# Normalisation two tiles ahead, early carried sums and first weights loaded a stage ahead, in a one-layer streaming encoder

### What is the reference?

```python
def layer(x, w, past):
    x = x + 0.5 * swiglu(rms_norm(x, w['ffn1_norm']), w['ffn1_w_gate'], w['ffn1_w_up'], w['ffn1_w_down'])
    h = rms_norm(x, w['mix_norm'])
    (qa, ka, va, qi, ki, wi, qb, kb, vb, zb, bb, ab, gate_a, gate_b) = split_columns(h @ w['w_in'])
    ...
    # oa: sparse attention over the 256 best keys by an indexer; ob: gated delta rule in chunks
    ya = oa.reshape(b, t, WIDTH_A) @ w['w_branch_a']
    yb = ob @ w['w_branch_b']
    merged = jax.nn.sigmoid(gate_a) * ya + jax.nn.sigmoid(gate_b) * yb
    x = x + merged @ w['w_out']
    x = x + 0.5 * swiglu(rms_norm(x, w['ffn2_norm']), w['ffn2_w_gate'], w['ffn2_w_up'], w['ffn2_w_down'])
    return x, ...
```

### What was edited?

In `NormTurn`, squares and roots run two tiles ahead. VectorE takes the mean of tile 0 between the first and second pair of carried adds, scales tile t+1 before it keeps the low part of tile t, and adds the carried products by a list, `ADDS_BEFORE`, earlier than before; TensorE turns the first tile one product later. In feed-forward 2, six and not twelve turned halves stand ahead of the first gate product (ten of them are turned among the carried products), and the first gate and up weights are split after tiles 2 and 3, in feed-forward 1 after tiles 0 and 1 (before: both after tile 0). In the small projections, the cast of their weights moves from ahead of the norm to behind its first tile. The first weight block of the turned projections is loaded during the small projections, that of the big projections at the head of the indexer scores, into one buffer that lives across these stages. To make room, the seven planes of masks of the delta rule are loaded in that stage and not in the small projections.

```diff
     def scalar(self, act, tile_ready, after_tile=None):
         self.nc.scalar.preload_act_table(ACT.Sqrt)
-        tile_ready(0)
-        self.square(0)
-        self.take_root(act, 0)
+        for t in range(2):
+            tile_ready(t)
+            self.square(t)
+            self.take_root(act, t)
         for t in range(NT):
-            if t + 1 < NT:
-                tile_ready(t + 1)
-                self.square(t + 1)
             self.keep_hi(act, 2 * t)
-            if t + 1 < NT:
-                self.take_root(act, t + 1)
+            if t + 2 < NT:
+                tile_ready(t + 2)
+                self.square(t + 2)
             self.keep_hi(act, 2 * t + 1)
+            if t + 2 < NT:
+                self.take_root(act, t + 2)
...
         if pending:
             pending.add(dve, 0)
+        self.take_mean(dve, 0)
+        if pending:
             pending.add(dve, 1)
-        self.take_mean(dve, 0)
+            pending.add(dve, 2)
         self.norm(dve, 0)
+        self.take_mean(dve, 1)
         for t in range(NT):
-            if pending and t + 2 < NT:
-                pending.add(dve, t + 2)
-            if t + 1 < NT:
-                self.take_mean(dve, t + 1)
-            self.keep_lo(dve, 2 * t)
+            if pending:
+                for ahead in ADDS_BEFORE[t]:
+                    pending.add(dve, ahead)
             if t + 1 < NT:
                 self.norm(dve, t + 1)
+            self.keep_lo(dve, 2 * t)
             self.keep_lo(dve, 2 * t + 1)
+            if t + 2 < NT:
+                self.take_mean(dve, t + 2)
...
-TURNS_IN_PENDING = {2: 0, 4: 1, 5: 2, 7: 3, 8: 4}
+TURNS_IN_PENDING = {3: 0, 5: 1, 6: 2, 7: 3, 8: 4}
+
+ADDS_BEFORE = [(3,), (4, 5), (6,), (7, 8)] + [()] * (NT - 4)
...
+        GATE_AFTER = 0 if start else 2
...
             def after_tile(t):
-                if t == 0:
-                    split_gate_up(0, 0)
+                if t == GATE_AFTER:
+                    split_gate(0, 0)
+                if t == GATE_AFTER + 1:
+                    split_up(0, 0)
...
-                while at < (2 * PER if pending else PER):
+                while at < PER:
                     norm.turn(pe, at)
                     at += 1
...
+def load_turned(eng, raw, w_in, n, landed):
+    w = w_in.rearrange("(k p) c -> p k c", p=P)
+    for i, c in enumerate(TURNED[n]):
+        eng.dma_start(raw[:, :, i * HD:(i + 1) * HD], w[:, :, c:c + HD]).then_inc(landed, 16)
...
-            sp.dma_start(const.rest[:], const_in[:, 0:IDENT, :]).then_inc(const_kept, 16)
+            sp.dma_start(const.rest[:], const_in[:, 0:LEVEL, :]).then_inc(const_kept, 16)
+            load_turned(sp, next_raw, w_in, 0, next_in)
...
             def after_tile(t):
+                if t == 0:
+                    act.wait_ge(w_raw, 16 * len(spans))
+                    nc.scalar.copy(w_hi[:], raw[:]).then_inc(w_split_hi, 1)
                 if t >= LAG:
                     keep(t - LAG)
-            act.wait_ge(w_raw, 16 * len(spans))
-            nc.scalar.copy(w_hi[:], raw[:]).then_inc(w_split_hi, 1)
             norm.scalar(act, tile_ready, after_tile)
...
         @block.sync
         def _(sp):
+            sp.dma_start(next_raw[:], next_w).then_inc(next_in, 16)
             for b in range(BATCH_S):
...
             load(0, 0)
+            sp.dma_start(masks[:], masks_in).then_inc(masks_kept, 16)
             load(1, 1)
...
             spread_g(0)
+            pool.wait_ge(masks_kept, 16)
             in_steps(pool, front, 0, NTP)
```

More of the change, by code:

```diff
@@ L385, in _, with split_gate @@
         def _(act):
-            def split_gate_up(n, q):
+            def split_gate(n, q):
                 if not known(n, 2):
@@ L390, in split_gate_up, with split_up @@
                 nc.scalar.copy(g_hi[:, q], raw_g[:]).then_inc(gu_hi, 1)
+            def split_up(n, q):
                 act.wait_ge(u_in, 16 * n + 16)
                 nc.scalar.copy(u_hi[:, q], raw_u[:]).then_inc(gu_hi, 1)
+            def split_gate_up(n, q):
+                split_gate(n, q)
+                split_up(n, q)
             def split_down(n, q):
@@ L603, in diagonal @@
     return flat.rearrange("p (b c) -> p b c", b=BATCH_S)[:, :, 0:SEQ_S]
+TURNED = ([(C_Q + HD * j, C_Q + HD * (4 + j)) for j in range(4)]
+          + [(C_K, C_K + HD), (C_QI, C_QI + HD), (C_QI + 2 * HD, C_QI + 3 * HD), (C_KI, C_KI)])
+def load_turned(eng, raw, w_in, n, landed):
+    w = w_in.rearrange("(k p) c -> p k c", p=P)
+    for i, c in enumerate(TURNED[n]):
+        eng.dma_start(raw[:, :, i * HD:(i + 1) * HD], w[:, :, c:c + HD]).then_inc(landed, 16)
 def project_small(nc, x, ident, ops, gain, hT_hi, hT_lo, w_in, va, small, new_k, new_v, new_ki, new_ks, new_vs, new_kis,
-                  const, const_in):
+                  const, const_in, next_raw):
     with Scope(nc, "ps_") as s:
@@ L618, in project_small @@
             s.sem(n) for n in ("w_raw", "w_split_hi", "w_split_lo", "projected", "kept", "copied", "const_kept"))
-        stored = s.sem("stored0"), s.sem("stored1")
+        stored, next_in = (s.sem("stored0"), s.sem("stored1")), s.sem("next_in")
         bank = [p_out[(t + 2) % 4] for t in range(4)]
@@ L645, in _ @@
             sp.wait_ge(const_kept, 16)
+            sp.wait_ge(next_in, 32)
         @block.scalar
@@ L708, in _, with project_turned @@
                         at += 1
-def project_turned(nc, const, decays, small, a_log, dt_bias, hT_hi, hT_lo, w_in, qkT, qiT):
+def project_turned(nc, const, decays, small, a_log, dt_bias, hT_hi, hT_lo, w_in, qkT, qiT, raw):
     with Scope(nc, "pt_") as s:
-        raw = s.sbuf("raw", [P, KD, P])
         w_hi, w_lo = s.sbuf("w_hi", [P, 2, KD, P], F32R), s.sbuf("w_lo", [P, 2, KD, P], F32R)
@@ L721, in project_turned @@
             s.sem(n) for n in ("w_raw", "w_split_hi", "w_split_lo", "projected", "copied", "upper_zero"))
-        w = w_in.rearrange("(k p) c -> p k c", p=P)
         block = s.block()
@@ L729, in _ @@
             nc.gpsimd.memset(qiT[0:HD, 3, :], 0.0)
-        starts = [(C_Q + HD * j, C_Q + HD * (4 + j)) for j in range(4)]
-        starts += [(C_K, C_K + HD), (C_QI, C_QI + HD), (C_QI + 2 * HD, C_QI + 3 * HD), (C_KI, C_KI)]
-        NB = len(starts)
+        NB = len(TURNED)
         @block.sync
         def _(sp):
[L737 to L743, removed]
+            decays.load(sp)
+            for n in range(1, NB):
+                sp.wait_ge(w_split_lo, n)
+                load_turned(sp, raw, w_in, n, w_raw)
         @block.scalar
@@ L747, in split @@
             def split(n):
-                act.wait_ge(w_raw, 32 * (n + 1))
+                if n:
+                    act.wait_ge(w_raw, 32 * n)
                 if n >= 2:
@@ L794, in _, with score @@
                                  lambda k: (hT_hi[:, k, mine], hT_lo[:, k, mine]), range(KD)).then_inc(projected, 1)
-def score(nc, const, qiT, small, cache_idx_k, scores):
+def score(nc, const, qiT, small, cache_idx_k, scores, next_raw, next_w):
     with Scope(nc, "sc_") as s:
@@ L812, in score @@
             s.sem(n) for n in names)
-        cache_in = (cache_in0, cache_in1)
+        cache_in, next_in = (cache_in0, cache_in1), s.sem("next_in")
         units = [(t, c, min(512, WIDTH[t] - c), h) for t in range(2, NTP) for c in range(0, WIDTH[t], 512)
@@ L827, in _ @@
                                  cache_idx_k[0, b].rearrange("(c p) d -> p c d", p=P)).then_inc(cache_in[b % 2], 16)
+            sp.wait_ge(next_in, 16)
         @block.gpsimd
@@ L914, in _, with select_and_project @@
                     mm.then_inc(logits, 1)
-def select_and_project(nc, const, hT_hi, hT_lo, w_in, scores, conv_w, state_conv, projected_d, conv_d, sums, tail):
+def select_and_project(nc, const, hT_hi, hT_lo, w_in, scores, conv_w, state_conv, projected_d, conv_d, sums, tail, raw):
     HIST = CONV_W - 1
@@ L973, in pair @@
             def pair(i, kind, sums_due):
-                load(2 * i, i * P + C_CONV)
+                if not known(i, 1):
+                    load(2 * i, i * P + C_CONV)
                 load(2 * i + 1, i * P + C_Z if kind == "z" else (i - HB) * P + C_GATE)
@@ L987, in split @@
             def split(n, q):
-                act.wait_ge(w_raw, 16 * n + 16)
+                if not known(n, 1):
+                    act.wait_ge(w_raw, 16 * n)
                 if not known(n, 2):
@@ L1669, in for_heads, with delta @@
     return ap.rearrange("p (a c) -> p a c", a=1).to_broadcast([P, n, ap.shape[-1]])
-def delta(nc, const, decays, inv_norm, conv_d, state_delta, out_d,
-          new_state, new_state_s):
+def delta(nc, const, decays, inv_norm, conv_d, state_delta, out_d, new_state, new_state_s, masks_in):
     beta, g, cum, c_key, c_last, last_p, last_s = (decays.beta, decays.g, decays.cum, decays.c_key, decays.c_last,
@@ L1688, in delta @@
         H2 = HB // 2
-        qkv = s.sbuf("qkv", [P, 2, NC, P])
+        qkv, masks = s.sbuf("qkv", [P, 2, NC, P]), s.sbuf("masks", [P, LEVELS_P, P])
```

(19 more changed lines are left out.)

### What did one profiled run look like?

One profiled execution on the slowest core, in us unless ns is written; L12 is line 12 of the kernel. 1 busy time (PEld: TensorE's weight loads), 2 busy tenths in 40 slices (PEclk: granted clock), 3 DMA queues, 4 the chain that ended last, 5 costly groups with the idle time before them and its releaser, 6 DMA issues. The chain is left out here.

```text
span 3149.6 us, 45727 instructions
## 1 busy us (share of the span) xinstructions
PE 2972.2 (94%) x16871; PEld 2791.1 (89%) x16871; DVE 1660.1 (53%) x3002; ACT 844.9 (27%) x1510; POOL 390.0 (12%) x297
## 2 busy tenths in 40 slices
PE   6999999999879899999798899879979999999998
PEld 6999999999779699999787899779879999999997
DVE  4444555444331488997254455267744455544445
ACT  4111111111122345553565223121231111111112
POOL 0000000000000044452310555020000000000000
PEclk9999999999989999999899999689989999999999
DMA  4111111110111022222101111242211111111111
GB/s 141 41 40 40 40 40 40 41 56 30 35 33 41 23 77 85 85 85 93 59 13 46 42 36 31 99 145 89 62 41 41 40 40 40 40 40 56 44 34 61
DMA packets 213687, 170.38 MB, mean 54 GB/s; under 512 B 30265, under 2 KB 194665, under 8 KB 213586
## 3 DMA queue, kind: packets, MB, share of 16 engines
q1 hardware_dynamic: 206530, 140.63, 15.4%
q10 hardware_dynamic: 4752, 18.94, 1.6%
q0 software_dynamic: 2304, 9.44, 0.8%
HBM read 136.61 MB, written 32.31 MB: 54 GB/s over the span
## 5 line engine op out<-in xcount | busy, mean ns | idle before, releaser
L480 DVE TENSOR_TENSOR ffn_prod<-ffn_silu,ffn_p_up 128x384 f32<-128x384 f32 x132 | 73.2, 554 | 768.8 <-ACT ffn_silu L408 768.8
L462 DVE SCALAR_TENSOR_TENSOR x<-ffn_p_down,x 128x512 f32<-128x512 f32 x738 | 474.9, 687 | 1.3 <-PE ffn_p_down L153 1.3
L153 PE MATMUL ffn_p_gate<-ffn_hT_hi,ffn_g_hi 128*128 128x384 f32 x1056 | 357.3, 338 | 19.8 <-ACT ffn_silu L408 10.8
L153 PE MATMUL ffn_p_gate<-ffn_hT_lo,ffn_g_hi 128*128 128x384 f32 x1056 | 355.7, 337 | 0.0
L153 PE MATMUL ffn_p_gate<-ffn_hT_hi,ffn_g_lo 128*128 128x384 f32 x1056 | 355.4, 337 | 0.0
L153 PE MATMUL ffn_p_up<-ffn_hT_hi,ffn_u_hi 128*128 128x384 f32 x1056 | 353.5, 335 | 0.0
L153 PE MATMUL ffn_p_up<-ffn_hT_hi,ffn_u_lo 128*128 128x384 f32 x1056 | 353.0, 334 | 0.0
L153 PE MATMUL ffn_p_up<-ffn_hT_lo,ffn_u_hi 128*128 128x384 f32 x1056 | 352.8, 334 | 0.0
L408 ACT ACTIVATE ffn_silu<-ffn_p_gate 128x384 f32<-128x384 f32 x132 | 65.0, 492 | 870.5 <-PE ffn_p_up L153 870.5
L153 PE MATMUL ffn_p_down<-o_c_hi,o_t_lo 128*128 128x512 f32 x756 | 295.3, 391 | 0.0
L153 PE MATMUL ffn_p_down<-o_c_lo,o_t_hi 128*128 128x512 f32 x756 | 294.8, 390 | 0.0
(11 more groups left out here) (363 smaller groups left out, 5429.0 us busy)
## 6 DMA issues: line engine op xcount, KB each, us to landing
ffn_raw_g<-in_ffn_w_gate SPq DMA_DIRECT2D x44, 512.0 KB, 5.1
ffn_raw_u<-in_ffn_w_up SPq DMA_DIRECT2D x44, 512.0 KB, 6.2
ffn_raw_d<-in_ffn_w_down SPq DMA_DIRECT2D x44, 512.0 KB, 3.6
sp_raw<-in_w_in SPq DMA_DIRECT2D x32, 512.0 KB, 4.0
projected_d<-sp_stage ACTq DMA_DIRECT2D x20, 576.0 KB, 2.8
conv_d<-sp_stage ACTq DMA_DIRECT2D x12, 576.0 KB, 3.2
dl_qkv<-conv_d SPq DMA_DIRECT2D x9, 768.0 KB, 5.3
mg_gate_a<-projected_d POOLq DMA_DIRECT2D x8, 576.0 KB, 4.0
```

The costliest lines, as they stand in the source:

```text
L153: mm = nc.tensor.matmul(out, stationary(k)[a], moving(k)[b], start=(start and at == 0 and i == 0), stop=(stop and 3 * at + i == n - 1))
L462: nc.vector.scalar_tensor_tensor(out=xs, in0=p_down[(NO * q + o) % 4][:], scalar=0.5, in1=xs, op0=ALU.mult, op1=ALU.add).then_inc(added, 1)
L480: nc.vector.tensor_tensor(prod[:, slot], silu[:, slot], p_up[slot][:, 0:TG], ALU.mult).then_inc(prod_done, 1)
```

### How long did it take before?

| what | value |
|---|---|
| median of 3 executions | 3147.29 us (3146.98 to 3147.63) |
| profiled execution: own time, span | 3151.34 us, 3149.6 us |
| TensorE (PE) busy | 2972.2 us, 94% of the span |
| VectorE (DVE) busy | 1660.1 us, 53% |
| ScalarE (ACT) busy | 844.9 us, 27% |
| GpSimd (POOL) busy | 390.0 us, 12% |
| mean granted TensorE clock | 0.968 of full speed |
| small projections, 845 to 860 us | PE busy 5.36 us, granted clock 0.68 |
| small projections, 880 to 900 us | PE busy 15.65 us, granted clock 0.83 |
| feed-forward 2, 2280 to 2300 us | PE busy 15.25 us, granted clock 0.91 |
| feed-forward 2, 2300 to 2320 us | PE busy 13.44 us, granted clock 0.83 |

### Faster or slower?

Faster: a run takes 1.1% less time than it did.

The changed kernel takes 3112.6 us, the median of four executions (3108.4 to 3119.7), against 3147.1 us of the kernel before on the same chip. The ratio is 0.9888, with a 95% interval of 0.9872 to 0.9904: about 35 us less, and inside the forecast range of 3102 to 3131 us. The profiled execution of the changed kernel took 3119.7 us, with a span of 3117.9 us; the spans differ by 31.7 us. TensorE is busy 2966.4 us (95%) at a mean granted clock of 0.972.

A forecast was written before the change was run, and what follows sets the result against it. Where the change acts, TensorE was taken to stand in waits made by ScalarE's and VectorE's order of work. Terms of 14 + 8 + 1 + 5 + 3 - 1 = 30 us gave 3117 us, range 3102 to 3131 us.

The forecast's parts named there:

- Small projections: Small projections: some 11 of 14 us of TensorE's waits go, and about 3 us more from a clock that stays up.
- The long scaling: Small projections: the scaling on VectorE that follows the first square and the queued adds takes 3.83 us.
- Feed-forward 2: Feed-forward 2: earlier adds remove most of 4.4 us, moved turned halves most of 4.6 us of issue: about 8 us.
- Borders: First turned projection's 10.5 us wait loses its load, 5 us; big projections lose 3.4 us behind their low part.
- Feed-forward 1: Feed-forward 1: the split of up leaves its first tile, saving 1 us.
- Costs: Early load in the scores delays their caches about 1 us; masks ahead of delta rule's second load, 0 to 1 us.
- The way to the other side: Three norms: ScalarE, squares two tiles ahead, holds high parts back; 54 turned halves wait about 1 us each: about 3160 us.

### Why was the prediction right, and which steps missed?

The main cause of the gain is VectorE's new order of work in the two stages that begin with carried products: adds early, each scaling ahead of the low parts of the tile before it, and the places of the turned halves that go with it. Put alone into the kernel before (with the new places of the first gate and up splits and of the masks' load), it took 3119.9 us against 3149.0 us of the kernel before beside it, and 26.4 us less by the stretches (13.3 us in feed-forward 2, 11.2 us in the small projections, 1.9 us ahead of them). Taken out of the changed kernel, it left 3143.7 us, a ratio to before of 0.9992 (0.9979 to 1.0004); that loss is larger than the order is worth by itself, since the late split of the first gate and up weights, which stayed, then stood ahead of two adds. The time came out of TensorE's waits. With the order alone, those in the small projections fell from 17.7 to 6.8 us: for turned halves from 9.6 to 2.2 us, for adds from 8.0 to 4.6 us. In the whole change the waits for adds, 8.0 us there and 4.4 us in feed-forward 2, are gone.

- **Small projections, forecast -14 us (11 of waits, 3 of the clock): measured -15.1 us.** Waits fell by 12.5 us, and TensorE's busy time for the same instructions by 2.7 us, with the granted clock of the stretch at 0.95 against 0.90. The mechanism held; that the size did is partly luck. The 11 us were to come out of 14 us, 4.4 us ahead of carried products and 9.6 us ahead of turned halves, and of these 8.8 us went (9.6 us became 5.2 us). The other 3.65 us were a wait for an add ahead of the first small projection, which the prediction had not counted. How the gain divides was not foreseen either: the late cast of the weights, named first in the prediction, is worth 3.1 us in the changed kernel, since with the cast in its old place the stretch took 77.2 and not 74.1 us; VectorE's order alone is worth 11.2 us.
- **The long scaling, 3.83 us before: the prediction listed it among the costs of the stage and gave no cause for it, nor said whether it would go.** It did not go. It moved to the third tile and grew to 5.76 us, and TensorE stood 3.0 us behind it. Its cause is GpSimd's subtraction of the weights: in a kernel that leaves the low part of these weights out, with a cast on ScalarE in its place, it took 1.28 us and the stretch 67.9 us, about 4.6 us of that difference by the subtraction.
- **Feed-forward 2, forecast -8 us: measured -10.5 us.** The wait for adds (4.4 us) is gone; the wait of 4.6 us ahead of the first gate product became one of 1.4 us. Waits fell by 7.4 us altogether (16.7 to 9.4 us behind the barrier), as forecast. The step that was short is the clock: it was counted in the small projections and not here, and it makes the other 3 us (TensorE busy 90.6 and not 93.8 us). About 1 us of it is chance: in the profiled execution of the kernel before, the clock stayed low longer behind the barrier, and the second add came 2.6 us after the first, against 1.5 us in the changed kernel; two kernels with the changed kernel's work in this place had 2.6 us as well. The place of the turned halves alone is 3.6 us of the 10.5 (100.3 against 96.7 us with twelve ahead of the gate).
- **Borders, forecast -5 and -3.4 us: measured -3.5 and -3.9 us.** The right kind, the first one over-sized: barrier, cast and subtraction leave 6.9 us of the wait of 10.5 us, where the prediction took 5.5 us.
- **Feed-forward 1, forecast -1 us: measured 0.** This step failed. The new split of gate and up and VectorE's order do help: in the two kernels that have them with squares one tile ahead, the first carried product of the next stage stood at 836.0 and 836.5 us, against 838.4 us before, and the first gate product behind the first silus at 52.6 and 51.9 us, against 54.8 us. Squares two tiles ahead take it back (838.4 and 55.0 us): the high part of the first tile's second half waits behind a square whose x has not landed, and starts at 12.36 and not 10.19 us. Kernels with the same work up to the carried product lie between 838.2 and 840.0 us, so the size is less sure than the way.
- **Costs, forecast +1 us in the scores and 0 to 1 us in the delta rule: measured +0.2 us and -0.3 us.** Neither cost can be seen, nor excluded: kernels with the same work in these stages lie between 47.1 and 49.1 us in the scores and between 344.5 and 354.9 us in the delta rule.
- **The way to the other side, ScalarE holding high parts back with squares two tiles ahead, at 1 us for each of 54 turned halves and about 3160 us: there is a loss, of about a sixth of 54 us, and only a part of it by that way.** (By that price the whole would be 3117 + 54 = 3171 us and not 3160 us.) With squares one tile ahead again, the three stretches with a norm were 2.4, 3.1 and 2.8 us shorter than in the changed kernel, 8.3 us together. The medians, 3109.5 and 3112.6 us, agree in sign, but their difference is inside the spread. The 2.4 us of feed-forward 1 are the way that was described. The 3.1 us of the small projections come from where GpSimd's subtraction then falls: the scaling it held took 3.29 us there and 5.76 us in the changed kernel, and TensorE waited 1.1 and not 3.0 us. In feed-forward 2 the waits differ by 0.4 us only, and 2.3 us are TensorE's busy time: the clock fell behind a wait of 2.55 us in the changed kernel and did not behind one of 2.17 us.

So the whole was right because the large terms were right in kind and near in size. That the sum came so near is partly luck: 1.5 us at the first border and 1 us in feed-forward 1 did not come, and 2.5 us more than forecast in feed-forward 2 and an uncounted wait of 3.65 us in the small projections made up for them. Open is how much of VectorE's part is the adds and how much the scalings ahead of the low parts, the places of the turned halves and the later weight splits: apart from six against twelve halves ahead of the gate, they were not run apart. In feed-forward 2, the adds of before can't be had with six turned halves ahead of the gate, since the last add would stand behind low parts of a tile that TensorE turns only after waiting for that add.

### What carries over to other kernels?

When TensorE waits for another engine, look at what stands ahead of the releasing instruction there, be it the add that frees a bank or the scaling of the next tile, and put that instruction as early as its data allow; here this was worth 26 us. Running squares further ahead on ScalarE was worth nothing and went with stretches 8 us longer. Where a square waits for a tile that has not landed, it holds back the work on the tile before it, as feed-forward 1 showed (2.4 us). Price a removed wait with its clock: 12.5 us of waits gave 15.1 us, 7.4 us gave 10.5 us. Keep elementwise work of GpSimd out of the time in which VectorE works on the chain with two operands from SBUF (about 4.6 us here). And when a part of a change is put back alone, look at what of the rest now stands in its way: with the late adds back, two weight splits of 2.4 us each stood ahead of adds that TensorE waited for.

### What did the runs show of the hardware that was not expected?

A VectorE instruction with two tensors from SBUF (the scaling: x and the gain) that began while GpSimd subtracted ended 1.1 us after GpSimd did, however long that was. The instruction of GpSimd in the changed kernel:

```profile
857.15 5.87 POOL L710 TENSOR_TENSOR ps_w_lo<-ps_raw,ps_w_hi 128x2656 fp32r<-128x2656 f32 x1 [856.70 <-ACT ps_w_hi L699]
```

It ends at 863.02 us, the scaling that began at 858.35 us at 864.11 us, 1.09 us later. In the six other kernels in which the subtraction ran, the same difference is 1.08 or 1.09 us (before the change: 855.34 and 856.42 us), with scalings of 1.86 to 5.76 us. A scaling with no subtraction beside it takes 1.28 us. So it was held, not slowed. The carried adds, with one operand from PSUM, took 0.69 us also during the subtraction. The Trainium skill's page "SBUF — State Buffer", section "Who interferes with whom", says that a VectorE instruction with two SBUF inputs contends with a GpSimd instruction that reads SBUF and that one with at most one SBUF input doesn't; the traces agree on both, and the kernel without the subtraction (1.28 us) shows the cause.
